# The sample tile's 64 tokens on both column halves of TensorE, in three products of a decoder layer

### Which function is being tuned?

```python
P = h @ p['w_in']                                   # its 512 value columns: P[..., OFF_FV:OFF_FF]   <- changed
...                                                 # RWKV-7 branch and FoX attention give y_r, y_f
merged = sigmoid(P[..., OFF_GR:OFF_GF]) * (y_r @ p['w_br_r']) + sigmoid(P[..., OFF_GF:IN_COLS]) * (y_f @ p['w_br_f'])
x = x + g1[:, None] * (merged @ p['w_out'])         # w_out is 1024 x 1024                           <- changed
h2 = modulate(x, p['norm2_g'], sh2, sc2)
# in moe_ffn: 64 experts, six chosen per token by a router on h2, and one shared expert of width 256
shared = (silu(h @ p['w_sh_gate']) * (h @ p['w_sh_up'])) @ p['w_sh_down']                           # <- changed
return routed + shared
```

### What does the change do?

For the sample tile alone, each stationary operand of 64 columns is used twice: on array columns 0 to 63 for one part of the output columns, and on 64 to 127 for the other, in turns, and the two results stand in PSUM partitions 0 to 63 and 64 to 127. In the value projection the moving operand of 512 columns is cut in two of 256. In the output product the sample tile leaves the pass over the first half of the columns; both halves are done at the end, and DVE then adds both. In the shared expert gate and up are the two parts, and in its down product the two halves of the columns. DVE and ACT read the second part from the upper partitions.

```diff
@@ which semaphore frees a weight block's slot
             if n < 26:
-                return xo_ps, NTT * (n - 23)
+                return xo_ps, 2 * NTP + 1
@@ ACT
-                act.wait_ge(x1_done, NTT + i + 1)
+                act.wait_ge(x1_done, NTP + i + 1 if i < NTP else 2 * NTT)
...
-                act.activation(h2[0:T, i, 512:], psum[0:T, 1 + 2 * (i % 2), :], ACT.Copy).then_inc(sd_out, 1)
+                act.activation(h2[0:T, i, 512:], psum[:, 1 + 2 * (i % 2), :] if i < NTP else psum[64:128, 0, :], ACT.Copy).then_inc(sd_out, 1)
@@ DVE
-                dve.tensor_copy(vtok[0:r, i, :], psum[0:r, 6 + i % 2, :]).then_inc(v_out, 1)
+                if i < NTP:
+                    dve.tensor_copy(vtok[:, i, :], psum[:, 6 + i % 2, :]).then_inc(v_out, 1)
+                else:
+                    for g in range(2):
+                        ins = dve.tensor_copy(vtok[0:NSM, NTP, 256 * g:256 * g + 256], psum[64 * g:64 * g + 64, 6, 0:256])
+                    ins.then_inc(v_out, 1)
...
+            def added_out_samples():
+                dve.wait_ge(xo_ps, 2 * NTP + 1)
+                for half in range(2):
+                    c = slice(512 * half, 512 * half + 512)
+                    then(dve.tensor_tensor(xo_tmp[0:NSM], psum[64 * half:64 * half + 64, 2, :], bc2[0:NSM, 0, 1, c], ALU.mult))
+                    done(dve.tensor_tensor(x1[0:NSM, NTP, c], x1[0:NSM, NTP, c], xo_tmp[0:NSM], ALU.add), x1_done)
+
-            for q in range(NTT):
+            for q in range(NTP):
                 added_out(q)
             for i in range(NTT):
-                added_out(NTT + i)
+                if i < NTP:
+                    added_out(NTP + i)
+                else:
+                    added_out_samples()
@@ PE: value projection
                 for c in range(DC):
-                    ins = pe.matmul(psum[0:r, 6 + i % 2, :], hT[:, c, 128 * i:128 * i + r], w[:, c, :], start=(c == 0), stop=(c == DC - 1))
+                    if i < NTP:
+                        ins = pe.matmul(psum[:, 6 + i % 2, :], hT[:, c, 128 * i:128 * i + r], w[:, c, :], start=(c == 0), stop=(c == DC - 1))
+                        continue
+                    for g in range(2):
+                        ins = pe.matmul(psum[64 * g:64 * g + 64, 6, 0:256], hT[:, c, NP_:NT], w[:, c, 256 * g:256 * g + 256],
+                                        start=(c == 0), stop=(c == DC - 1))
@@ PE: output product
+            def project_out_samples():
+                ws = landed(24), landed(25)
+                pe.wait_ge(x1_done, 2 * NTP - 2)
+                for a in range(DC):
+                    for g in range(2):
+                        ins = pe.matmul(psum[64 * g:64 * g + 64, 2, :], mergedT[:, a, NP_:NT], ws[g][:, a, :], start=(a == 0), stop=(a == DC - 1))
+                ins.then_inc(xo_ps, 1)
...
-            for q in range(NTT):
+            for q in range(NTP):
                 project_out(q)
             for i in range(NTT):
-                project_out(NTT + i)
+                if i < NTP:
+                    project_out(NTP + i)
+                else:
+                    project_out_samples()
@@ PE: shared expert, gate and up
-                    ins = pe.matmul(psum[0:T, 4 + i % 2, EFF * k:EFF * k + EFF], hT[:, c, 128 * i:128 * i + T],
+                    if i == NTP:
+                        k, c = n % 2, n // 2
+                    dst = psum[:, 4 + i % 2, EFF * k:EFF * k + EFF] if i < NTP else psum[64 * k:64 * k + 64, 4, 0:EFF]
+                    ins = pe.matmul(dst, hT[:, c, 128 * i:128 * i + T],
@@ PE: shared expert, down
+                if i == NTP:
+                    for c in range(2):
+                        for half in range(2):
+                            ins = pe.matmul(psum[64 * half:64 * half + 64, 0, :], actT_s[0][:, c, 0:T],
+                                            wd[:, D * c + 512 * half:D * c + 512 * half + 512], start=(c == 0), stop=(c == 1))
```

More of the change, by code:

```diff
@@ L1319, in _ @@
                 dve.wait_ge(v_ps, i + 1)
-                r = tile_rows(i)
-                dve.tensor_copy(vtok[0:r, i, :], psum[0:r, 6 + i % 2, :]).then_inc(v_out, 1)
+                if i < NTP:
[4 more added lines that the diff above has]
+                    ins.then_inc(v_out, 1)
             dve.wait_ge(f_act, 2)
@@ L1605, in added_out @@
             def added_out(q):
-                i, half = q % NTT, q // NTT
-                r, kind = tile_rows(i), i // NTP
+                i, half = q % NTP, q // NTP
                 dve.wait_ge(xo_ps, q + 1)
                 c = slice(512 * half, 512 * half + 512)
-                then(dve.tensor_tensor(xo_tmp[0:r], psum[0:r, q % 3, :], bc2[0:r, 0, kind, c], ALU.mult))
-                done(dve.tensor_tensor(x1[0:r, i, c], x1[0:r, i, c], xo_tmp[0:r], ALU.add), x1_done)
-            for q in range(NTT):
+                then(dve.tensor_tensor(xo_tmp, psum[:, q % 3, :], bc2[:, 0, 0, c], ALU.mult))
+                done(dve.tensor_tensor(x1[:, i, c], x1[:, i, c], xo_tmp, ALU.add), x1_done)
+            def added_out_samples():
[5 more added lines that the diff above has]
+            for q in range(NTP):
                 added_out(q)
             for i in range(NTT):
-                added_out(NTT + i)
+                if i < NTP:
+                    added_out(NTP + i)
+                else:
+                    added_out_samples()
                 r, kind = tile_rows(i), i // NTP
@@ L1631, in shared_product @@
                     dve.wait_ge(sg_tr, i - 1)
-                dve.tensor_tensor(act_s[i % 2][0:T], sil_s[i % 2][0:T], psum[0:T, 4 + i % 2, EFF:2 * EFF], ALU.mult).then_inc(sg_mul, 1)
+                dve.tensor_tensor(act_s[i % 2][0:T], sil_s[i % 2][0:T], psum[:, 4 + i % 2, EFF:2 * EFF] if i < NTP else psum[64:128, 4, 0:EFF], ALU.mult).then_inc(sg_mul, 1)
             def group_order(tiles):
@@ L2391, in project_out @@
             def project_out(q):
-                i, w = q % NTT, landed(24 + q // NTT)
-                r = tile_rows(i)
+                i, w = q % NTP, landed(24 + q // NTP)
                 if q >= 3:
@@ L2396, in project_out @@
                 for a in range(DC):
-                    ins = pe.matmul(psum[0:r, q % 3, :], mergedT[:, a, 128 * i:128 * i + r], w[:, a, :], start=(a == 0), stop=(a == DC - 1))
+                    ins = pe.matmul(psum[:, q % 3, :], mergedT[:, a, 128 * i:128 * i + 128], w[:, a, :], start=(a == 0), stop=(a == DC - 1))
+                ins.then_inc(xo_ps, 1)
[5 more added lines that the diff above has]
+                        ins = pe.matmul(psum[64 * g:64 * g + 64, 2, :], mergedT[:, a, NP_:NT], ws[g][:, a, :], start=(a == 0), stop=(a == DC - 1))
                 ins.then_inc(xo_ps, 1)
@@ L2460, in shared_out @@
                     pe.wait_ge(sd_out, i - 1)
-                for half in range(2):
+                if i == NTP:
                     for c in range(2):
-                        ins = pe.matmul(psum[0:T, half + 2 * (i % 2), :], actT_s[i % 2][:, c, 0:T],
-                                        wd[:, D * c + 512 * half:D * c + 512 * half + 512], start=(c == 0), stop=(c == 1))
+                        for half in range(2):
+                            ins = pe.matmul(psum[64 * half:64 * half + 64, 0, :], actT_s[0][:, c, 0:T],
+                                            wd[:, D * c + 512 * half:D * c + 512 * half + 512], start=(c == 0), stop=(c == 1))
+                else:
+                    for half in range(2):
+                        for c in range(2):
+                            ins = pe.matmul(psum[:, half + 2 * (i % 2), :], actT_s[i % 2][:, c, :],
+                                            wd[:, D * c + 512 * half:D * c + 512 * half + 512], start=(c == 0), stop=(c == 1))
                 ins.then_inc(sd_ps, 1)
```

### Where does the old version spend its time?

One profiled execution on the slowest core, in us unless ns is written; L12 is line 12 of the kernel. 1 busy time (PEld: TensorE's weight loads), 2 busy tenths in 40 slices (PEclk: granted clock), 3 DMA queues, 4 the chain that ended last, 5 costly groups with the idle time before them and its releaser, 6 DMA issues.

```text
span 1966.3 us, 33052 instructions
## 1 busy us (share of the span) xinstructions
PE 1786.0 (91%) x12221; PEld 1199.8 (61%) x12221; DVE 608.3 (31%) x1287; ACT 408.9 (21%) x958; POOL 329.7 (17%) x545
## 2 busy tenths in 40 slices
PE   4999988799888999996999999989999999999966
PEld 3777632588754655554777746666666666666632
DVE  1331026434424464442000035911111111111147
ACT  2010025122114333433000002111111111111121
POOL 4000000335201003331000000012222222222210
PEclk9999988799957999997999999999999999999988
DMA  9212137000105159998220042159999999999976
GB/s 289 83 43 97 44 110 262 30 3 3 23 4 191 61 152 318 326 330 287 80 72 14 20 152 70 65 225 396 382 382 392 366 390 389 382 390 379 381 252 240
DMA packets 127043, 396.96 MB, mean 202 GB/s; under 512 B 31320, under 2 KB 33370, under 8 KB 105302
## 3 DMA queue, kind: packets, MB, share of 16 engines
q1 hardware_dynamic: 101654, 333.00, 45.2%
q0 software_dynamic: 25280, 62.46, 9.1%
HBM read 381.64 MB, written 36.54 MB: 213 GB/s over the span
## 4 chain that ended last, share of the span: by engine, by line
PE 69%; DMA 12%; DVE 8%; issue 5%; ACT 3%; SPq 3%; POOL 0%; ACTq 0%; DVEq 0%; POOLq 0%
PE psum L2532 12%; PE psum L2386 10%; PE psum L1920 9%; DMA arena<-in_w_exp_up 9%; PE psum L2537 3%; PE psum L2562 3%; SPq L398 3%; PE psum L2275 2%; PE psum L2397 2%; PE psum L2329 2%; PE psum L2568 2%; PE psum L2291 1%; PE psum L2293 1%; PE psum L1862 1%; PE psum L2240 1%
## 5 line engine op out<-in xcount | busy, mean ns | idle before, releaser
L2532 PE MATMUL psum<-arena 128*128 128x256 f32 x1024 | 231.6, 383 | 7.9 <-DMA arena<-in_w_exp_up 6.8
L2532 PEld LDWEIGHTS psum<-arena 128*128 128x128 f32 x1024 | 192.6, 190 | 58.8 <-issue 30.4
L2386 PE MATMUL psum<-arena 128*128 128x288 f32 x768 | 191.5, 412 | 15.1 <-DMA arena<-in_w_in 11.0
L1920 PE MATMUL psum<-arena 128*128 128x292 f32 (+1 forms) x736 | 184.5, 412 | 2.0 <-DVE arena L1261 2.0
L2386 PEld LDWEIGHTS psum<-arena 128*128 128x128 f32 x768 | 147.9, 193 | 58.5 <-issue 15.7
L1920 PEld LDWEIGHTS psum<-arena 128*128 128x128 f32 (+1 forms) x736 | 137.4, 187 | 49.0 <-issue 7.6
L686 POOL TENSOR_TENSOR arena<-arena 64x256 f32<-64x256 f32 x102 | 75.1, 737 | 428.0 <-DVE arena L1371 388.9
L1770 DVE TENSOR_TENSOR arena<-arena,psum 128x256 f32<-128x256 f32 x64 | 22.8, 356 | 333.4 <-ACT arena L1127 333.4
L2537 PE MATMUL psum<-arena 128*64 128x256 f32 x1024 | 117.8, 379 | 1.8 <-ACT arena L1120 0.8
L2562 PE MATMUL psum<-arena 128*128 128x512 f32 x256 | 115.2, 592 | 0.0
L2537 PEld LDWEIGHTS psum<-arena 128*64 128x64 f32 x1024 | 84.0, 134 | 45.6 <-issue 23.8
(11 more groups left out here) (489 smaller groups left out, 2582.8 us busy)
## 6 DMA issues: line engine op xcount, KB each, us to landing
arena<-in_w_exp_gate SPq DMA_DIRECT2D x64, 1024.0 KB, 7.6
arena<-in_w_exp_up SPq DMA_DIRECT2D x64, 1024.0 KB, 11.5
arena<-in_w_exp_down SPq DMA_DIRECT2D x64, 1024.0 KB, 12.1
arena<-in_cache_v POOLq DMA_DIRECT2D x128, 256.0 KB, 5.5
arena<-in_cache_k SPq DMA_DIRECT2D x128, 256.0 KB, 5.3
arena<-in_w_ada SPq DMA_DIRECT2D x12, 2048.0 KB, 10.1
arena<-in_w_in SPq DMA_DIRECT2D x10, 2048.0 KB, 8.1
arena<-ykD SPq DMA_DIRECT2D x3, 3072.0 KB, 17.2
```

The source lines that it names most:

```text
L1920: ins = pe.matmul(psum[0:M, banks[k], 0:NCOL // 2], w[:, c, :], hT[:, c, NCOL // 2 * k:NCOL // 2 * (k + 1)], start=(c == 0), stop=(c == DC ...
L2386: ins = pe.matmul(psum[:, b0 + half, 0:NT // 2], w[:, a, col], src[:, a, NT // 2 * half:NT // 2 * (half + 1)], start=(a == 0), stop=(a == ...
L2532: ins = pe.matmul(psum[:, 2, EFF * k:EFF * k + EFF], hgT[0][:, c, :], wgu[0][:, k, c, :], start=(c == 0), stop=(c == DC - 1))
```

### What were the times without the change?

| what | value |
|---|---|
| time, median of 3 runs | 1965.17 us |
| profiled execution: own time, span | 1968.18 us, 1966.3 us |
| mean granted clock of PE | 0.941 of full speed |
| PE busy | 1786.0 us, 91% of the span |
| DVE, ACT, POOL busy | 608.3, 408.9, 329.7 us |
| chain that ended last, by engine | PE 69%, DMA 12%, DVE 8%, issue 5%, ACT 3% |
| DMA moved | 396.96 MB, mean 202 GB/s |

### What happened to the run time?

The kernel now needs 0.74% less time.

With the change the kernel took 1949.91 us (median of 6 runs, 1944.07 to 1955.17), beside 1962.01 us for the kernel before (6 runs). The recorded ratio of the two kernels is 0.9926, 95% interval 0.9906 to 0.9946: a gain of 14.5 us, between 10.6 and 18.4. The quotient of the two medians is 0.9938, a gain of 12.1 us; it lies inside that interval.

What follows compares the result with a forecast made beforehand. PE was taken to bound the kernel at all three changed places. Gains of 3.4 + 5.1 + 3.5 + 1.7 = 13.7 us, less 1.5 for the expert loop, led to 1953 us, range 1947 to 1961.

Steps and rivals of the forecast that it cites:

- 1.5 us taken off: Expert loop: 1.5 us deducted from the summed gain, since the loop also waits for weights at about 390 GB/s.
- The step of the expert loop: Value projection, priced at the expert loop's 0.115 us a record at 256 columns: 7.1 us become 3.7, a gain of 3.4.
- The output product, 14.2 us to 7.7, less 1.4 for the later adds, net 5.1 us: Samples' output product: 32 records at 0.242 us gain 6.5 us; DVE's adds behind the last matmul leave net 5.1.
- The later adds: Behind the output product's last matmul: DVE adds both halves where it added one, costing another 0.70 + 0.70 = 1.4 us.
- The shared expert's last tile, 3.5 + 1.7 us, if the gathered rows have landed: Shared expert: gate and up gain 3.5 us, down 1.7, counting only if first experts' gathered rows land by about 1286 us.
- The other side, no overlap, about 1967 us: All changed products: halves don't overlap, nothing gained, later adds stay, about 1967 us; no chance of its own given.

### Why was the prediction right?

Predicted were 1953 us (1947 to 1961) and a gain of 12 us; measured were 1949.91 us and 14.5 us (10.6 to 18.4), both within what was given. The difference of the medians is 12.1 us. The main cause is what it named: matmuls of 64 stationary columns on the two column halves of the array run at the same time. With the same order and place of work, but both results on one half, the kernel took 1963.5 us, 0.9993 (0.9981 to 1.0005) of the kernel before, and the samples' output product 13.9 us; on two halves that product took 7.05. That the total came out so close is in part luck: it contains 1.5 us taken off for a reason that the runs don't bear out, and times of one kernel scatter by more than that.

Point by point:

- **The step of the expert loop carries over.** The prediction took its price of a record on alternating halves from the expert loop, which already works so. It held: 7.1 us became 3.7 in the value projection and 7.2 became 3.7 in the shared gate and up, both now 32 matmul records at 0.115 us. The Trainium skill, "TensorEngine Tiling (Array Packing)", Key Properties, says that different tiles of the array can load weights and multiply in parallel; the trace agrees: in the samples' output product two weight loads start 0.01 us apart and two matmul records too, each pair 0.43 us after the last.
- **The output product, 14.2 us to 7.7, less 1.4 for the later adds, net 5.1 us.** The product took 7.05 us, and by that the net gain was 14.2 - 7.05 - 1.4, about 5.7. The stage says 5.4 to 5.7: 81.7 us, where the unchanged one took 87.1 to 87.4 without a wait for DVE's first add that comes and goes. The term was mis-sized: 0.242 us a record was the mean over groups of 8, each of which ends with a last matmul whose 0.59 us count in full. In the product of the change each half has 16 records, 0.43 us apart, and pays that end once: 15 x 0.43 + 0.59 = 7.04. The later adds were as forecast: the two further DVE steps stand in the chain at 0.71 and 0.70 us, and with both results on one half, where only the adds were left of the change, the stage took 88.9 us, 1.5 to 1.8 more than before without the wait. With this part alone changed the kernel took 0.9965 (0.9951 to 0.9979) of before.
- **The shared expert's last tile, 3.5 + 1.7 us, if the gathered rows have landed.** They had: in the changed kernel the two gathers are issued by 1267.0 us and land about 3.8 us after issue, so by 1270.8, and the loop's first transposes start at 1273.7. The stage from the slot table to the expert loop went from 18.4 to 13.5 us, 4.9 us. In the changed kernel too, the stretch of 1.3 us between the last copy out of PSUM and the loop's first transposes is the length it had (1.24 before).
- **1.5 us taken off because the expert loop also waits for weights.** The reason failed. PE's waits for those weights in gate and up were 6.8 us before and 6.0 after. The loop did take 1.1 us more after the change than before, but it took 672.7 to 675.1 us over eight kernels, and with the shared expert alone changed it took 672.7, less than the 673.4 of before. So that it gives anything back is not shown. Its first gate and up product did grow, from 9.03 to 9.78 us, and that is the clock. In both profiles the granted clock stands at its lower level (1.2 GHz) for 6.8 us at the start of the loop. Before, that began 0.2 us ahead of the loop's first transposes, and 3.8 us of it fell into the product; with the change it began 0.8 us behind their start, and 5.3 us fell into it. In all eight kernels the product took 7.1 us plus half of the time that its clock was low. What the product lost the transposes ahead of it gained (1.50 us in place of 1.99), so that from the loop's first transpose to the product's end it took 12.1 us for 11.8. The term should have been nothing, or 0.3.
- **The other side, no overlap, about 1967 us.** It was the right rival. With both results on one half nothing overlapped, and that kernel came out at the time of before: 0.9993, where the rival's 1.4 us more would be 1.0007, outside the interval of 0.9981 to 1.0005 by little.

Summed from the groups and stages, the change is worth 3.4 + 5.7 + 4.9 = 14.0 us, against 13.7 in the prediction's sum before the 1.5 us were taken off, and 14.5 in the recorded ratio. The profiled spans differ by 18.1 us. Of the 4 us more, 3.7 lie in a stretch of 840 us without one changed instruction, which took between 834.7 and 845.4 us over eight kernels.

### What carries over to other kernels?

When a tile gives TensorE 64 stationary columns, put two parts of its output on the two column halves. Here this halved its PE time (float32, 256 and 512 moving columns). The cost was that both results are read out behind the last matmul: 1.4 us in the output product, where DVE's adds are on the longest chain. Price it from a row of the same length, since a short row carries its last matmul's full duration. Before crediting a gain of half a per cent to a change, compare a stretch of the trace that it doesn't touch: here one of 840 us moved by 10 us between eight kernels that are the same there.

### What did the runs show of the hardware?

- **The halves need not take turns matmul by matmul.** Blocks of two float32 matmuls (four records) on each half took 7.2 us where strict turns took 7.05, and a product of four records on one half and then four on the other was as fast as in turns (1.9 us). With 16 and 16 records it took 12.3 us, with no overlap 13.9, so about four records of 0.43 us overlap at a border, where the trace has four pairs that start together. The Trainium skill, "TensorE: Matmul & The Clock Gate", The mechanism, says that matmuls keep the program's order in start and end. Were each to start only once the one ahead had started in the array, the 16 and 16 records would overlap by one step of 0.43 us at most, for 13.5 us. The measurement decides: 12.3 us. Where the waiting records stand is not shown.
- **Alternating between two PSUM banks on the same column half gains nothing**: 13.9 us for 32 records, as one bank after the other would give (31 steps of 0.43 and an end of 0.59).
